# Down projection split by even and odd rows: operand sums stored by the up projection, weight residues shared by VectorE and GpSimd, another product order

## The chip, the cores and the metric

The kernel runs on one core of a Trainium2 chip. Its time is device microseconds of one execution, compared by the median of several. Every wait named below is a wait on a semaphore; the engines (TensorE, VectorE, ScalarE, GpSimd, and SyncE, which issues most DMAs) each work through a queue of their own in the order in which the program was written.

## The reference

Three blocks are run one after the other on a sequence of 1024 rows of 1024 columns. Each has a mixer (an LRU with a convolution; mLSTM, retention and RWKV-7; gated delta networks with spatial gating), then an output projection and a feed-forward part. Only the last two parts matter here:

```python
# blocks 1 and 3, hidden width 4096
x = x + mix @ w_out
ff = jnp.square(jax.nn.relu(rms_norm(x, gain) @ w_ff1))
x = x + ff @ w_ff2
# block 2, hidden width 2816
x = x + (jax.nn.silu(h @ w_gate) * (h @ w_up)) @ w_down
```

All of it is float32.

## The kernel before, in words

`back` (L532) does the output projection, the up projection and the down projection of one block, and is called once for each of the three blocks. Activations are kept transposed: 128 features on the partitions, 1024 positions along the free dimension. A float32 product is made of three TensorE products of rounded operands: high by high, high by low, low by high. "High" is a copy that ScalarE rounds (`ring_hi` L721 for weights, `quad_hi` L772 for activations), "low" is the residue, the value less its high part (`ring_lo` L899 on GpSimd for weights, `quad_lo` L1192 on VectorE for activations).

A **pair** is two tiles of 128 outputs. Instead of eight block products, a pair is made by a scheme of seven, named P1 to P7, as in Strassen and Winograd: the weights of the pair are split into four blocks (two tiles by two halves of the reduction), the activations into four (two halves of the reduction by two halves of the positions, 512 each). Four weight blocks are *mixed* by additions on VectorE (`mix` L1020 to L1033, 128x512 each, for P5, P6, P7 and P3); the seven activation operands, quads of 128x2048, are four of the blocks and three sums of them. One product is 4 x 3 matmuls of 512 columns. Results go to PSUM banks: P1, P6 and P7 of a pair use the same bank one after the other, P5 and P3 another. So P6 has to wait until P1's result has been read.

The **up projection** has 16 pairs (22 in block 2) and keeps its seven activation operands. ScalarE copies P1, P6 and P7 from PSUM (`snaps`), VectorE adds (`up_step` L1069, lines L1092 to L1109) and applies the norm with ReLU, or with the gate (L1115, L1117); in block 2 it also forms the product (L1123). SyncE stores the hidden rows to DRAM (`tiles_out`).

The **down projection** has a longer reduction. It is cut in chunks of eight hidden rows (three chunks, in block 2 two) with four pairs each, and a last rest of eight (six) rows that is done by plain products (`product` L206), whose residues `rest_hi` (L807), L1188 on VectorE and L927 on GpSimd make. VectorE adds each result to `h` (`down_step` L1134, `add` L1128). Each change of chunk needs seven new activation operands. Where a chunk starts after pair L, they are made during pairs L and L+1 (`quads_of`), each as soon as the last product with the old one is over: loads of 1 MB from DRAM into four buffers `c.xs` (three of which are loaded twice), three subtractions on VectorE in pair L-1 (L1200, L1204, L1208), one on GpSimd (L919), seven high copies on ScalarE, six residues on VectorE and one on GpSimd (L923). The sums need both halves of the reduction, which are rows 0 to 3 and 4 to 7 of a chunk.

The order of work is written by hand. Weights' high and low blocks pass through a ring of four: block n+4 is made when product n is over. GpSimd makes all of the residues. The order of the products in a pair is `ORDER`, in the last pair `FINAL`:

```python
ORDER = ("P1", "P5", "P6", "P2", "P7", "P4", "P3")
FINAL = ("P7", "P4", "P3", "P1", "P5", "P6", "P2")
```

In the down projection VectorE's queue of a pair is, for each product, the additions of its result, then mixes for the next pair (three behind P5's addition, one behind P2's), then a residue of the change of chunk. TensorE's waits on these additions are in `seventh` (L939 to L979).

## Time and profile before

| what | value |
|---|---|
| median of 3 runs | 4364.73 us (4351.81 to 4364.96) |
| profiled execution | 4362.36 us, span 4359.5 us |
| TensorE, VectorE, ScalarE, GpSimd busy | 86%, 59%, 37%, 35% |
| granted TensorE clock, mean | 0.928 |
| pairs of block 1, 2, 3 | from 509 to 1108, 2143 to 2770, 3636 to 4238 us |
| end of the up projection in them | at 831, 2582 and 3957 us |

The span is the time from the first to the last instruction of the program. The pairs of the three blocks are 86 of equal length but for waits, and take 42% of the span. "Busy" of TensorE is modelled, since its matmuls are pipelined; where it is busy without a break, its matmuls follow on each other at the clock's rate. A wait whose releaser the profile does not know is written as "issue". The clock is given in parts of the full one, 2.4 GHz.

### The profile page before, as it was taken

What the parts mean: (1) busy time and instruction counts of PE and PEld (TensorE: products, weight loads), DVE (VectorE), ACT (ScalarE), POOL (GpSimd) and SP (SyncE); (2) the same over time, 40 slices, a digit from 0 to 9 for tenths busy, and PEclk for the clock granted to TensorE, in tenths of its full rate; (3) what the DMA queues carried; (4) which work ended last, traced back from release to release, by engine and by line L of the source; (5) the groups of instructions that cost most, each with busy time, mean ns of one, the idle gap of its engine ahead of it and who ended that gap; (6) DMA issues with size and microseconds to landing.
All of it is one profiled execution on the core that took longest, in us unless ns stands there. A gap on an engine that the chain in (4) does not pass through costs nothing. (4 is left out here: it accounts for less than half of the span.)

```text
span 4359.5 us, 46685 instructions
## 1 busy us (share of the span) xinstructions
PE 3762.1 (86%) x17658; PEld 3122.2 (72%) x17658; DVE 2593.4 (59%) x2646; ACT 1616.7 (37%) x2171; POOL 1533.9 (35%) x1110
## 2 busy tenths in 40 slices
PE   9965999888989986756999988999844979998887
PEld 8953788777778776645788867878733957887676
DVE  3677745766444556355766676544767546457753
ACT  2503444433322234244433333453244554443331
POOL 1110355666312210200354466422210514556661
PEclk9987999999999988878999999999966989999999
DMA  3310233543133322242222243222262532344331
GB/s 132 100 49 19 68 116 110 170 149 122 39 130 114 106 85 56 86 145 105 68 87 87 78 155 107 77 87 92 103 159 43 157 126 92 116 145 155 125 98 58
DMA packets 494980, 448.81 MB, mean 103 GB/s; under 512 B 102724, under 2 KB 414532, under 8 KB 494760
## 3 DMA queue, kind: packets, MB, share of 16 engines
q1 hardware_dynamic: 485400, 411.66, 30.5%
q10 hardware_dynamic: 9360, 34.21, 2.0%
q8 instruction: 139, 2.28, 0.2%
q14 instruction: 81, 0.66, 0.0%
HBM read 321.77 MB, written 124.04 MB: 102 GB/s over the span
## 5 line engine op out<-in xcount | busy, mean ns | idle before, releaser
L899 POOL TENSOR_TENSOR c_wlo<-ff_spare,c_whi 128x512 fp32r<-128x512 f32 x315 | 483.9, 1538 | 428.6 <-ACT c_whi L721 428.6
L192 POOL TENSOR_TENSOR w_wlo<-w_raw,w_whi 128x1024 fp32r<-128x1024 f32 x60 | 155.9, 2599 | 675.4 <-ACT w_whi L186 675.4
L976 PE MATMUL c_acc<-c_hi,c_whi 128*128 128x512 f32 x928 | 366.3, 395 | 27.7 <-issue 25.4
L978 PE MATMUL c_acc<-c_lo,c_whi 128*128 128x512 f32 x928 | 365.6, 394 | 0.0
L979 PE MATMUL c_acc<-c_hi,c_wlo 128*128 128x512 f32 x928 | 365.2, 394 | 0.0
L721 ACT ACTIVATE c_whi<-ff_spare 128x512 fp32r<-128x512 f32 x315 | 197.6, 629 | 405.4 <-PE c_acc L979 403.3
L976 PE MATMUL c_acc<-ff_quad,c_whi 128*128 128x512 f32 x696 | 284.5, 409 | 50.6 <-issue 27.9
L899 POOL TENSOR_TENSOR w_wlo<-ff_spare,w_whi 128x512 fp32r<-128x512 f32 x152 | 240.4, 1584 | 201.3 <-ACT w_whi L721 201.3
L1128 DVE TENSOR_TENSOR h<-h,c_acc 128x512 f32<-128x512 f32 x265 | 176.2, 681 | 216.6 <-PE c_acc L979 216.6
L192 POOL TENSOR_TENSOR c_wlo<-c_raw,c_whi 128x1024 fp32r<-128x1024 f32 (+1 forms) x53 | 129.2, 2439 | 441.2 <-ACT c_whi L186 441.2
L978 PE MATMUL c_acc<-ff_quad,c_whi 128*128 128x512 f32 x696 | 280.0, 402 | 0.0
L979 PE MATMUL c_acc<-ff_quad,c_wlo 128*128 128x512 f32 x696 | 279.5, 402 | 0.0
L976 PEld LDWEIGHTS c_acc<-c_hi,c_whi 128*128 128x128 f32 x928 | 176.8, 191 | 67.8 <-issue 28.3
L221 PE MATMUL c_acc<-c_hi,w_whi 128*128 128x512 f32 x512 | 206.4, 403 | 11.6 <-POOL w_wlo L192 11.6
L1033 DVE TENSOR_TENSOR ff_spare<-ff_spare 128x512 f32<-128x512 f32 x172 | 195.8, 1153 | 18.6 <-POOL c_wlo L899 7.7
L979 PEld LDWEIGHTS c_acc<-c_hi,c_wlo 128*128 128x128 f32 x928 | 176.9, 191 | 37.5
L978 PEld LDWEIGHTS c_acc<-c_lo,c_whi 128*128 128x128 f32 x928 | 176.7, 190 | 37.0
L222 PE MATMUL c_acc<-c_lo,w_whi 128*128 128x512 f32 x512 | 201.1, 393 | 0.0
L223 PE MATMUL c_acc<-c_hi,w_wlo 128*128 128x512 f32 x512 | 200.9, 392 | 0.0
L186 ACT ACTIVATE w_whi<-w_raw 128x1024 fp32r<-128x1024 f32 x60 | 63.5, 1058 | 365.6 <-PE c_acc L223 332.0
L976 PEld LDWEIGHTS c_acc<-ff_quad,c_whi 128*128 128x128 f32 x696 | 137.0, 197 | 85.9 <-issue 57.1
L221 PE MATMUL c_acc<-pair,w_whi 128*128 128x348 f32 (+1 forms) x512 | 177.7, 347 | 20.3 <-POOLq L166 20.3
(714 smaller groups left out, 10030.0 us busy)
## 6 DMA issues: line engine op xcount, KB each, us to landing
c_xs<-hidden SPq DMA_DIRECT2D x67, 1024.0 KB, 9.0
hidden<-h SPq DMA_DIRECT2D x76, 512.0 KB, 2.6
proj<-c_xs ACTq DMA_DIRECT2D x49, 512.0 KB, 2.6
w_raw<-in_w_in SPq DMA_DIRECT2D x48, 512.0 KB, 4.2
c_raw<-in_w_ff SPq DMA_DIRECT2D x36, 512.0 KB, 4.4
ff_spare<-in_w_ff SPq DMA_DIRECT2D x28, 512.0 KB, 5.4
h<-proj SPq DMA_DIRECT2D x25, 512.0 KB, 5.8
c_raw<-in_w_in SPq DMA_DIRECT2D x25, 512.0 KB, 3.9
```

The source lines that it names most:

```text
L186: act.activation(s.whi[b][:, 0:kt, :], raw[:, 0:kt, :], ACT.Copy).then_inc(s.hi[b], 1)
L192: pool.tensor_tensor(s.wlo[b][:, 0:kt, :], raw[:, 0:kt, :], s.whi[b][:, 0:kt, :].bitcast(F32), ALU.subtract).then_inc(s.lo[b], 1)
L221: pe.matmul(out, s.whi[b][:, k, :], x_hi, start=(k == 0), stop=False)
L222: pe.matmul(out, s.whi[b][:, k, :], x_lo, start=False, stop=False)
L223: mm = pe.matmul(out, s.wlo[b][:, k, :], x_hi, start=False, stop=(k == kt - 1))
L721: act.activation(ring(s.whi, n), weight_of(n), ACT.Copy).then_inc(s["w_up"], 1)
L899: pool.tensor_tensor(ring(s.wlo, n), weight_of(n), ring(s.whi, n).bitcast(F32), ALU.subtract)\
L976: pe.matmul(to, hi[:, k, :], q_hi[q][:, k, :], start=fresh and k == 0, stop=False, skip_group_check=not fresh)
L978: pe.matmul(to, hi[:, k, :], q_lo[q][:, k, :], start=False, stop=False, skip_group_check=not fresh)
L979: mm = pe.matmul(to, lo[:, k, :], q_hi[q][:, k, :], start=False, stop=k == HK - 1, skip_group_check=not fresh)
L1033: tt(S_[m], a_, b_, op).then_inc(s["mix"], 1)
L1128: tt(h, h, bank(p, name_), ALU.add).then_inc(s["ev"], 1)
```

## The change

What it does:

- The halves of the reduction of a chunk are its even and its odd rows. The sums of the activation operands then need only two rows that follow on each other; VectorE makes them during the up projection (`row_sums`, four subtractions of 128x512 for a row of the new layout) and SyncE stores them beside the rows (1 MB more for each). In block 2 the product of a pair goes to a buffer of its own, for two pairs by turns. At a change of chunk the operands are loaded ready; ScalarE makes the high parts and VectorE all seven residues.
- Of the weights' residues, VectorE makes P1's, P5's and P7's in pairs of the up projection and P4's, P7's, P5's and P2's in those of the down projection, but not in the first and last pair and in the two pairs at a change of chunk.
- The down projection's order is P1, P5, P2, P6, P4, P3, P7, and the last pair's P7, P4, P3, P1, P2, P5, P6. The additions and mixes follow it.
- The residues of the rest are all made by VectorE.

```diff
 ORDER = ("P1", "P5", "P6", "P2", "P7", "P4", "P3")
-FINAL = ("P7", "P4", "P3", "P1", "P5", "P6", "P2")
+DOWN = ("P1", "P5", "P2", "P6", "P4", "P3", "P7")
+FINAL = ("P7", "P4", "P3", "P1", "P2", "P5", "P6")
+BLOCK_OF = (4, 0, 1, 6, 2, 3, 7)
+DVE_UP, DVE_DOWN = ("P1", "P5", "P7"), ("P4", "P7", "P5", "P2")
...
+    spread = [p > 0 and p != pairs - 1 and p not in L and p - 1 not in L for p in range(pairs)]
+    on_dve = [spread[n // 7] and at_product[n] in (DVE_UP if n // 7 < ups else DVE_DOWN) for n in range(N)]
+    dve_to = [sum(on_dve[:n + 1]) for n in range(N)]
+    turns = [[QUAD[name_] for name_ in order[p]] for p in L]
+    rows = 2 * 4 * chunks
...
+        def half_of(tile, j, p):
+            return tile[:, HK * j:HK * j + HK, :] if p < ups else tile.rearrange("p (k two) e -> p two k e", two=2)[:, j, :, :]
+
+        def row_of(p):
+            return c.xs[2][:, (p % 2) * SEQ:(p % 2) * SEQ + SEQ] if p < rows else places(p)[1]
...
+                    if r is not None and 0 <= r < 4 * chunks:
+                        sp.wait_ge(s["tq"], 4 * r + 4)
+                        sp.dma_start(block_rows(r, 0, 4), xs[3]).then_inc(s["st_t"], 16)
+
+                def quad_in(ch, k):
+                    sp.dma_start(xs[k % 4], hid[4 * ch:4 * ch + 4, BLOCK_OF[turns[ch][k]]].rearrange("k p t -> p k t"))\
+                        .then_inc(s[f"x_in{k % 4}"], 16)
...
                 for n in range(N):
-                    p, j = divmod(n, 7)
-                    while ahead < N and before[ahead] <= n:
-                        ring_lo(ahead)
-                        ahead += 1
-                    if p in L and j == 5:
...
-                        pool.tensor_tensor(xs[0], xs[1], xs[0], ALU.subtract).then_inc(s["xt3"], 1)
-                    if p - 1 in L and j == 1:
...
-                        pool.tensor_tensor(q_lo[6], xs[1], q_hi[6].bitcast(F32), ALU.subtract).then_inc(s["xr6"], 1)
-                    if p == pairs - 1 and j < 4 and 2 * j + 1 < last_k:
...
-                        pool.tensor_tensor(xlo[k], r_tile(k), xhi[k].bitcast(F32), ALU.subtract)\
-                            .then_inc(s["r_odd"], 1)
+                    if not on_dve[n]:
+                        ring_lo(n)
...
                         if name_ == "P7":
-                            pe.wait_ge(s["ev"], E[p] + 3)
+                            pe.wait_ge(s["ev"], E[p] + 4)
...
+                    if j == 2:
+                        row_sums(p)
...
+                def row_sums(p):
+                    r = p // 2 - 1 if gated else p - 1
+                    if not 0 <= r < 4 * chunks or gated and p % 2:
+                        return
+                    b1, b2 = (row_of(p - 2), row_of(p - 1)) if gated else places(p - 1)[0:2]
+                    dve.wait_ge(*((s["hid"], p) if gated else (s["sqr"], 2 * p)))
+                    if r:
+                        dve.wait_ge(s["st_t"], 16 * r)
+                    tt(T_[0], second_half(b1), first_half(b1), ALU.subtract).then_inc(s["tq"], 1)
+                    tt(T_[2], second_half(b2), second_half(b1), ALU.subtract).then_inc(s["tq"], 1)
+                    dve.wait_ge(s["tq"], 4 * r + 1)
+                    tt(T_[1], second_half(b2), T_[0], ALU.subtract).then_inc(s["tq"], 1)
+                    dve.wait_ge(s["tq"], 4 * r + 3)
+                    tt(T_[3], first_half(b2), T_[1], ALU.subtract).then_inc(s["tq"], 1)
...
                     if j == 0:
...
                         add(p, h1, first_half, "P1", 0)
-                        if p in L:
+                    if j == 1:
+                        add(p, h2, second_half, "P5", 0)
+                        if p + 1 < pairs - 1:
                             mix(p + 1, 0)
                             mix(p + 1, 1)
...
                     if j == 2:
+                        add(p, h1, first_half, "P2", 1)
+                    if j == 3:
                         add(p, h1, second_half, "P6", 0)
-                    if j == 3:
-                        add(p, h1, first_half, "P2", 1)
-                        if p + 1 < pairs:
+                        if p + 1 < pairs - 1:
                             mix(p + 1, 3)
...
                     if j == 4:
+                        add(p, h2, first_half, "P4", 0)
...
+                    if j == 5:
+                        add(p, h1, second_half, "P3", 4)
+                        if p + 1 < pairs - 1:
+                            mix(p + 1, 2)
+                    if j == 6:
                         add(p, h2, second_half, "P7", 2)
-                        add(p, h2, first_half, "P7", 0)
...
+                        add(p, h2, first_half, "P7", 5)
...
                 def quads_of(p, j):
-                    if p + 1 in L:
-                        ch = L.index(p + 1)
...
-                            tt(xs[1], xs[1], xs[0], ALU.subtract).then_inc(s["xt"], 1)
...
-                            tt(xs[2], xs[2], xs[1], ALU.subtract).then_inc(s["xt"], 1)
...
-                            tt(xs[3], xs[3], xs[2], ALU.subtract).then_inc(s["xt"], 1)
...
+                    if p in L and 1 <= j < 5:
+                        quad_turn(L.index(p), j - 1)
+                    if p in L and j == 6:
+                        quad_turn(L.index(p), 4)
                     if p - 1 in L and j == 0:
-                        quad_lo(L.index(p - 1), 4, xs[0])
+                        quad_turn(L.index(p - 1), 5)
+                    if p - 1 in L and j == 2:
+                        quad_turn(L.index(p - 1), 6)
...
                     quads_of(p, j)
+                    for m in range(n, N):
+                        if on_dve[m] and before[m] == n:
+                            ring_lo(m)
```

## Rows read from the trace of the kernel before

**Rows 1.** The page's first part: busy time, share of the span, instructions.

```profile
PE 3762.1 (86%) x17658; PEld 3122.2 (72%) x17658; DVE 2593.4 (59%) x2646; ACT 1616.7 (37%) x2171; POOL 1533.9 (35%) x1110
```

**Rows 2.** Stretches: length, PE, PEld, DVE, ACT, POOL busy, clock, DMA, GB/s.

```profile
577.70:768.00 190.30, 190.30 (x841) 157.59 (x840) 97.02 (x101) 77.83 (x120) 99.15 (x70) 1.00 0.35 111
806.20:863.60 57.40, 44.30 (x169) 35.30 (x168) 47.52 (x31) 26.14 (x28) 42.25 (x17) 0.88 0.50 165
902.50:956.30 53.80, 42.54 (x170) 33.95 (x170) 42.02 (x30) 21.37 (x21) 38.23 (x17) 0.90 0.32 98
806.20:1050.50 244.30, 206.59 (x842) 166.45 (x841) 183.48 (x145) 86.61 (x98) 164.92 (x77) 0.93 0.42 134
2534.40:2712.80 178.40, 149.43 (x590) 119.47 (x589) 138.19 (x103) 61.66 (x72) 116.57 (x53) 0.90 0.43 138
3931.10:4180.50 249.40, 211.08 (x841) 169.73 (x840) 182.22 (x144) 87.04 (x98) 164.24 (x77) 0.91 0.41 131
2200.00:2524.00 324.00, 324.00 (x1432) 268.26 (x1431) 205.28 (x188) 116.42 (x188) 161.22 (x119) 1.00 0.27 84
```

**Rows 3.** Timeline at a change of chunk of block 1: start, length, [idle before].

```profile
924.12 4.63 POOL L919 TENSOR_TENSOR c_xs<-c_xs 128x2048 f32<-128x2048 f32 x1
924.62 6.28 DVE L1192 TENSOR_TENSOR ff_quad<-c_xs,ff_quad 128x2048 fp32r<-128x2048 f32 x1 [1.78 <-ACT ff_quad L772]
...
934.11 0.68 DVE L1128 TENSOR_TENSOR h<-h,c_acc 128x512 f32<-128x512 f32 x1
...
934.89 0.77 PE L976 MATMUL c_acc<-c_hi,w_whi 128*128 128x512 f32 x1 [4.61 <-issue]
...
937.98 7.83 DVE L1033 TENSOR_TENSOR ff_spare<-ff_spare 128x512 f32<-128x512 f32 x3
...
938.56 5.03 POOL L923 TENSOR_TENSOR ff_quad<-c_xs,ff_quad 128x2048 fp32r<-128x2048 f32 x1
...
939.29 0.45 PE L978 MATMUL c_acc<-c_lo,w_whi 128*128 128x512 f32 x1
...
946.51 0.77 PE L976 MATMUL c_acc<-ff_quad,w_whi 128*128 128x512 f32 x1 [3.81 <-issue]
```

**Rows 4.** Groups of VectorE in ten up pairs of block 1 (busy, mean ns, idle).

```profile
L1117 DVE SCALAR_TENSOR_TENSOR h<-h 128x1024 f32<-128x1024 f32 x21 | 46.1, 2194 | 1.5
L1033 DVE TENSOR_TENSOR ff_spare<-ff_spare 128x512 f32<-128x512 f32 x20 | 14.6, 732 | 5.6 <-POOL w_wlo L899 4.7 <-DVE ff_spare L1033 0.5
```

**Rows 5.** Groups over the whole span: mixes, residues of operands, their high copies.

```profile
L1033 DVE TENSOR_TENSOR ff_spare<-ff_spare 128x512 f32<-128x512 f32 x172 | 195.8, 1153 | 18.6 <-POOL c_wlo L899 7.7 <-POOL w_wlo L899 5.9 <-DVE ff_spare L1033 0.5
...
L1192 DVE TENSOR_TENSOR c_lo<-c_xs,c_hi 128x2048 fp32r<-128x2048 f32 x32 | 88.5, 2772 | 8.4 <-ACT c_hi L772 8.4
...
L772 ACT ACTIVATE c_hi<-c_xs 128x2048 fp32r<-128x2048 f32 x32 | 61.0, 1907 | 8.0 <-DMA c_xs<-hidden 7.9
```

**Rows 6.** Timeline of VectorE, two mixes of the last up pair, block 1.

```profile
815.22 1.79 DVE L1033 TENSOR_TENSOR ff_spare<-w_raw 128x512 f32<-128x512 f32 x1
817.11 0.69 DVE L1033 TENSOR_TENSOR ff_spare<-ff_spare,w_raw 128x512 f32<-128x512 f32 x1
```

**Rows 7.** DMA issues of the page: KB of each, us from issue to landing.

```profile
c_xs<-hidden SPq DMA_DIRECT2D x67, 1024.0 KB, 9.0
```

**Rows 8.** Groups of VectorE in 16 up pairs of block 2.

```profile
L1123 DVE TENSOR_TENSOR h<-h 128x1024 f32<-128x1024 f32 x15 | 21.2, 1411 | 27.0 <-ACT h L814 27.0
```

**Rows 9.** Timeline of pair 0 of block 1, VectorE's addition and TensorE's P3.

```profile
533.10 0.69 DVE L1100 TENSOR_TENSOR c_xs<-c_xs,c_acc 128x512 f32<-128x512 f32 x1
...
533.89 0.77 PE L976 MATMUL c_acc<-ff_quad,w_whi 128*128 128x512 f32 x1 [3.91 <-issue]
```

**Rows 10.** Timeline where the last pair of block 1 ends.

```profile
1106.01 3.36 POOL L927 TENSOR_TENSOR ff_edge<-c_xs,ff_edge 128x1024 fp32r<-128x1024 f32 x1
...
1109.33 4.67 POOL L192 TENSOR_TENSOR w_wlo<-w_raw,w_whi 128x1024 fp32r<-128x1024 f32 x2
...
1111.78 0.76 PE L221 MATMUL c_acc<-ff_quad,w_whi 128*128 128x512 f32 x1 [4.00 <-issue]
```

More of the change, by code:

```diff
@@ L551, in back @@
     N, total = 7 * pairs, 2 * outs
-    order = [FINAL if p == pairs - 1 else ORDER for p in range(pairs)]
+    order = [ORDER if p < ups else FINAL if p == pairs - 1 else DOWN for p in range(pairs)]
     at_product = [order[n // 7][n % 7] for n in range(N)]
@@ L577, in back @@
         xs = [c.xs[i][:, :].rearrange("p (k t) -> p k t", t=HALF_T) for i in range(4)]
+        T_ = [xs[3][:, i, :] for i in range(4)]
         r_tile = lambda k: c.xs[k // 2][:, (k % 2) * SEQ:(k % 2) * SEQ + SEQ]
@@ L592, in weight_of @@
                 return S_[MIXED[name_]]
-            return {"P1": one[:, 0:HK, :], "P2": one[:, HK:KD, :], "P4": two[:, HK:KD, :]}[name_]
+            return {"P1": half_of(one, 0, p), "P2": half_of(one, 1, p), "P4": half_of(two, 1, p)}[name_]
         def ring(t, n):
@@ L645, in chunk_in @@
                         sp.wait_ge(s["inv2"], 1)
                         sp.wait_ge(s["ev"], E[2])
-                    else:
-                        for i in (4, 6, 3, 5):
-                            sp.wait_ge(s[f"xr{i}"], QUADS_AT_FIRST[i] + ch)
-                    stored = KD * ch + KD if gated else HK * ch + HK
-                    sp.wait_ge(s["st_b"], 16 * stored)
-                    if not gated:
-                        sp.wait_ge(s["st_a"], 16 * stored)
-                    for i, (k_half, t_half) in enumerate(((0, 0), (0, 1), (1, 1), (1, 0))):
-                        quad_in(ch, i, k_half, t_half)
+                        sp.wait_ge(s["st_t"], 16 * 4 * chunks)
@@ L657, in _ @@
+                        sp.wait_ge(s["st_b"], 16 * (rows if gated else rows // 2))
+                        if not gated:
+                            sp.wait_ge(s["st_a"], 16 * rows // 2)
+                    else:
+                        for k in (3, 4, 5, 6):
+                            slot_free(ch - 1, k)
+                    for k in range(4):
+                        quad_in(ch, k)
                 for it in range(ready, KD):
@@ L1026, in mix @@
                     if m == 1:
-                        dve.wait_ge(s["mix"], 4 * p + 1)
+                        dve.wait_ge(s["mix"], mixed_by(p, 0))
                     if m == 3:
-                        dve.wait_ge(s["mix"], 4 * p + 2)
-                    a11, a12, a21, a22 = one[:, 0:HK, :], one[:, HK:KD, :], two[:, 0:HK, :], two[:, HK:KD, :]
+                        dve.wait_ge(s["mix"], mixed_by(p, 1))
+                    a11, a12, a21, a22 = (half_of(t, j, p) for t in (one, two) for j in range(2))
                     a_, b_, op = ((a21, a22, ALU.add), (S_[0], a11, ALU.subtract), (a11, a21, ALU.subtract),
@@ L1097, in up_step @@
                             dve.wait_ge(s["w_low"], 3)
-                        else:
+                        elif not gated or p > rows:
                             dve.wait_ge(s["st_b"], 16 * p)
```

184 lines of the change are left out of this document (76 added, 108 removed).

## The prediction

> **What bounds the kernel now.** I read the busy table of the page first: TensorE is busy for 86% of the span and no other engine for more than 59% [rows 1]. So a change to VectorE and GpSimd work pays only where TensorE waits for them. The second view is the table of stretches [rows 2]. Ten pairs of the up projection take 190.3 us, 19.03 us a pair or 2.72 us a product, at a granted clock of 1.00, and TensorE is busy for all of them [rows 2]. The stretches around the changes of chunk are different: 244.3 us for ten pairs in block 1, 178.4 us for seven in block 2, 249.4 us for ten in block 3 [rows 2]. Against 19.03 us a pair that is 54.0 + 45.2 + 59.1 = 158.3 us lost. This is all that the main part of the change can win. One change of chunk inside the down projection (pairs L and L+1) takes 53.8 us for two pairs, 15.7 us lost; the one at the end of the up projection 57.4 us, 19.3 us lost [rows 2]. The mean clock of these blocks is 0.90 to 0.93: after a gap of 4.61 us the matmuls start 0.43 us apart from 934.89 to 939.29, the 1.2 GHz level, against 2.72/12 = 0.23 us at full clock [rows 2, 3]; over these ten starts that is 2 us.
>
> Why TensorE waits is seen in the three queues from 924 us on. P6 of the second pair may start only when P1's addition is done, because both use one PSUM bank. VectorE does that addition at 934.11, since in front of it stands the residue of a 2048 wide operand that took 6.28 us, beside GpSimd's own 2048 wide subtraction of 4.63 us; TensorE's P6 starts at 934.89, right behind the addition [rows 3]. The second gap is the same thing: three mixes take 7.83 us beside GpSimd's 5.03 us operation (0.73 us each on the mean in the steady stretch), P6's addition comes after them, and P7 starts at 946.51 [rows 3, 4]. So the stalls are additions late in VectorE's queue, and GpSimd's long operations make them later. For a chunk VectorE does three 2048 wide subtractions (L1200, L1204, L1208) and six residues, GpSimd one of each.
>
> **The change, part by part.**
>
> *Sums made in the up projection.* Gone for each of eight chunks: three VectorE subtractions of the size of a residue (2.77 us on the mean) and GpSimd's 4.63 us one. GpSimd's 5.03 us residue goes to VectorE at some 2.8 us [rows 3, 5]. The operand stays 1 MB a quarter, 28 + 28 MB of loads as now, so landings stay near 9.0 us [rows 7]. New are four 512 wide subtractions a row, 12 + 8 + 12 rows, 128 in all, each like a mix: 0.69 us free, 1.79 us when it meets GpSimd [rows 6]. They are done while TensorE has no waits, and I price this below. New too is a store of 1 MB a row; SP issues it after the tile stores and before the weight loads two pairs on. The DMA engines are at 0.35 in the steady stretch with 2 MB a pair [rows 2], so about 0.5 with 3 MB; a weight tile is half the size of such a quad, and is issued about when a pair's P2 ends, 8 us before the next pair begins, in which they are mixed. I take nothing; a weight tile would have to land later than the 9.0 us of a quad before it cost anything.
>
> *Other product order in the down projection.* P2 comes before P6 and P7 last, so P6 comes three products after P1 (5.4 us of slack in place of 2.7) and P7 two after P6. The rest of block 1's loss (54.0 less the changes of chunk) are single waits of P7 in the pairs ahead, from P6's late addition; they go. Even and odd rows for the halves only change the step between runs of 128 columns that VectorE, ScalarE and GpSimd read; counts and sizes stay. I take nothing; no row has such a step, and the nearest bound is that a mix doubles from 0.69 us, as when contended, which the 1.1 below covers in part.
>
> *A change of chunk, walked through.* Prices: an addition 0.68, a residue of 2048 columns 2.76, a mix 1.1 (between 0.69 and 1.79) us [rows 3, 5, 6]. Time runs from the start of pair L; product j ends at 2.72(j+1). VectorE's queue: P1's addition 3.4; P5's, two mixes and residue 0 to 11.1; addition and residue 1 to 14.5; addition (P6's, before P7 starts at 16.3), mix, residue 2 to 19.1; addition and residue 3 to 22.5; addition and mix 24.3; two additions and residue 4 to 28.4; P1's addition of the next pair 29.1. P6 wants to start at 27.2 and starts at 29.1. Then residue 5 to 31.8, addition and two mixes 34.7, addition and residue 6 to 38.1, P6's addition 38.8. TensorE ends P6, P4, P3 at 37.3 and waits for 38.8 with P7: the two pairs end at 41.5 in place of 38.1. 3.4 us are lost, and the slower clock behind two gaps adds 1 to 2. I take 5.5. If all the mixes cost 1.79 and the residues 3.36 us, six and seven of them add 8.3: 12 us. ScalarE adds 1.91 us [rows 5] to at most 1.1 us a product (77.8 us for 70, all told [rows 2]): less in the down projection, where it has only weights beside, and about the 2.72 us of a product at the end of the up projection; the reloads of slots 0 to 2 start at 11.1, 14.5 and 19.1 and land 9 us later, before VectorE comes to their residues. GpSimd makes all seven weight residues there and can be held up by each of VectorE's, while only four products fit in the ring: tight, and I keep 5 us over all stages for it.
>
> At the end of the up projection the same walk has two activations of 2.2 us in the queue [rows 4]. P3 waits for P5's addition (1.5 us), and P3 of the next pair for residue 6 (3.3 us and the clock behind it): 7 us, from 5 to 14. In block 2 the product of gate and up (1.41 us, twice [rows 8]) comes on top: 10 us. There are five changes of the first kind and three of the second: 5 x 5.5 + 7 + 7 + 10 = 51.5 us remain of 158.3. Gain 107 us.
>
> *Residues on VectorE.* Three of seven in an up pair, four of seven in a down pair away from the changes, 208 in all. GpSimd is no bound there (99 of 190 us busy), so nothing is won. VectorE had 97.0 us in ten pairs of block 1 [rows 2]; four sums and three residues a pair at 0.9 us make 9.7 + 6.3 = 16.0 of 19.03. In block 2 it is 12.1 us a pair (205.3 us in 324.0 [rows 2]) and 5 operations on the mean, 16.6, but 18.4 in an even pair. There P3 waits at 16.3 for P5's addition. Ahead of it stand the product (to 6.3), three mixes, four sums, an addition, a mix and a residue, 13.3 in all at 0.69 each, and ScalarE's copy at 14.3: it is done at 15.0. At 1.15 us each, the mean of 172 mixes [rows 5], it is 18.7: 0 to 2.4 us in eight pairs, and I take 3 us for all. In blocks 1 and 3 it is 15.1, nothing (at 1.15 us 16.9: 0.6 us in 24 pairs, 14 us). In pair 0 a residue comes ahead of P5's addition, and P3 waits for that addition already (3.91 us of idle, TensorE at 533.89 behind the addition of 533.10 [rows 9]): 0.9 us in each of three stages, 2.7.
>
> Here a rule speaks against the change: each GpSimd operation that reads SBUF can hold up each VectorE one of two SBUF operands. The rows show it: a mix takes 0.69 or 1.79 us, while an addition that reads PSUM stays at 0.68 us beside GpSimd too [rows 3, 6]. The Trainium skill, SBUF — State Buffer, section "SBUF: two separate sides", calls it an exclusive lock, held for the whole instruction. The trace agrees (6.28 us beside 4.63). What it would do at its worst is the rival below.
>
> *End of the down projection.* The remaining rows' residues leave GpSimd, so that its weight residue no longer stands behind a 3.36 us one (at 1106.01, then 4.67 us for two from 1109.33); TensorE waited 4.00 us for it [rows 10]. GpSimd then needs 2.3 us behind ScalarE's half, which is due about when the last product ends or before it: 1.7 to 4 us won, and I take 3 in each of blocks 1 and 3, 6 us.
>
> **The sum.** The profiled execution took 4362.4 us with a span of 4359.5, 2.4 us under the median of 4364.7, and the latter is what I predict against. 107 + 6 - 5 - 3 - 2.7 = 102.3: 4362.4 - 102.3 = 4260, and 4262 against the median.
>
> **Rivals.**
> *A. The new queue is nearly as late.* With contended prices at each change: 5 x 12 + 14 + 14 + 17 = 105 remain, 53 won, less 5, 19 and 14 for GpSimd and the up pairs: 15 to 50 us won, 4315 to 4350. For it: VectorE still has over 25 us of work in the first of two pairs. Against it: the 6.28 and 7.83 us came from GpSimd's 4.63 and 5.03 us operations, and these are gone. 17%.
> *B. VectorE becomes the bound of the up projection (slower).* If each added operation waits for a GpSimd one and costs 1.79 us, a pair of block 1 or 3 takes 9.7 + 7 x 1.79 = 22.2 us, 3.2 more, in 24 pairs, and block 2's some 2.0 more in 18: 113 us, and with gaps at each pair the slower clock doubles some of it. That eats the 107 and gives 4370 to 4400. It begins at (19.03 - 9.7)/7 = 1.33 us an operation and turns the sign at 1.8. The mixes cost 0.73 us on the mean in the steady stretch, 1.15 over the whole span with the changes of chunk in it [rows 4, 5], and GpSimd has only four of its operations (99.2/70 = 1.4 us [rows 2]) a pair left. 7%.
> *C. It does not do what it says.* The waits move to the operand loads, or to the stored sums, and most of the 158 us stays as another wait: within 13 us of before, 4%. Operand loads that land in 9.0 us [rows 7] and are issued a pair before their use speak against it.
> The forecast has the other 72%, from 4235 (3.4 us for each change and 5 at the end of the up projection leave 32 of 158) to 4310.
>
> **Numbers.** 4262, and 4225 to 4330: below, the 4235 and some us for a GpSimd that is in VectorE's way less; above, half of A. B, C and the rest of A are left out. A measurement of this kernel can tell about 0.3% (13 us) from no change. Faster by more than that: forecast and A, 0.88; same 0.05; slower 0.07.
>
> **What would show it.** Right: TensorE's stretches at the changes of chunk shrink from 54 to 57 us to 42 to 48 for two pairs; the 1200 lines and GpSimd's 2048 wide ones are gone; up pairs stay at 19.0 us; VectorE's busy time rises by some 250 us, GpSimd's falls by 400; the wait of 4.00 us at the end becomes about 1. Wrong: up pairs over 19.3 us, or gaps over 4 us left behind VectorE's additions.

## The result, and the profile after

The changed kernel took 4217.0 us in the median of four runs (4216.6 to 4217.2), against 4363.6 us for the kernel before: a ratio of 0.967, 95% interval 0.965 to 0.969. The forecast was 4262 us with a range from 4225 to 4330; the result is 8 us below it. The profiled execution's span fell from 4359.5 to 4215.4 us, so 144.1 us were won where the sum said 102.3.

The page of the changed kernel, its busy times, the traffic and two of the DMA issues (KB of each, us from issue to landing), against [rows 1, 7]:

```profile
PE 3710.3 (88%) x17658; PEld 3087.9 (73%) x17658; DVE 2728.3 (65%) x2977; ACT 1617.3 (38%) x2171; POOL 1113.3 (26%) x875
...
HBM read 321.77 MB, written 157.60 MB: 114 GB/s over the span
...
c_xs<-hidden SPq DMA_DIRECT2D x67, 1024.0 KB, 8.5
hidden<-c_xs SPq DMA_DIRECT2D x32, 1024.0 KB, 5.4
```

VectorE did 135 us more, not the 250 that were forecast, GpSimd 421 us less. Part of the difference is that the mixes became shorter: their largest group [rows 5] fell from 1.15 to 0.85 us on the mean, 51 us in all. The operands still land in under 9 us, in spite of the stores of the sums (32 of 1 MB).

The stretches that answer to [rows 2], with the same columns; first ten up pairs of block 1, then the ten, seven and ten pairs around the changes of chunk in blocks 1, 2 and 3, and seventeen up pairs of block 2:

```profile
574.00:764.40 190.40, 190.40 (x842) 157.66 (x841) 154.38 (x171) 77.84 (x120) 54.35 (x40) 1.00 0.55 166
802.50:1005.40 202.90, 195.28 (x842) 159.49 (x841) 155.68 (x158) 86.95 (x98) 108.56 (x52) 0.98 0.51 161
2477.30:2623.80 146.50, 136.59 (x589) 110.98 (x588) 113.93 (x108) 61.72 (x72) 75.61 (x38) 0.99 0.52 168
3840.10:4043.00 202.90, 195.31 (x841) 159.48 (x840) 155.65 (x157) 87.03 (x98) 108.56 (x52) 0.98 0.50 161
2134.60:2458.30 323.70, 323.70 (x1430) 268.03 (x1429) 257.61 (x271) 116.19 (x187) 95.78 (x68) 1.00 0.35 109
```

An up pair still takes 19.04 us in all three blocks with TensorE busy throughout, although VectorE's share there went from 51% to 81%. The 244.3 + 178.4 + 249.4 us around the changes became 202.9 + 146.5 + 202.9, and the clock there rose from 0.90 to 0.93 up to 0.98 or more. Of the 158.3 us lost, 38.5 are left.

VectorE's queue in the second pair of the change that answers to [rows 3] (the pair starts at 905.10), and the two starts of TensorE that still wait in it:

```profile
905.78 2.78 DVE L1219 TENSOR_TENSOR c_lo<-c_xs,c_hi 128x2048 fp32r<-128x2048 f32 x1
...
911.38 2.28 DVE L1219 TENSOR_TENSOR ff_quad<-c_xs,ff_quad 128x2048 fp32r<-128x2048 f32 x1
913.59 0.67 DVE L1150 TENSOR_TENSOR h<-h,c_acc 128x512 f32<-128x512 f32 x1
914.18 2.76 DVE L1219 TENSOR_TENSOR ff_quad<-c_xs,ff_quad 128x2048 fp32r<-128x2048 f32 x1
...
917.47 2.88 DVE L1036 TENSOR_TENSOR ff_spare<-ff_spare 128x512 f32<-128x512 f32 x2
...
920.87 2.28 DVE L1219 TENSOR_TENSOR ff_quad<-c_xs,ff_quad 128x2048 fp32r<-128x2048 f32 x1
923.07 0.68 DVE L1150 TENSOR_TENSOR h<-h,c_acc 128x512 f32<-128x512 f32 x1
```

```profile
914.36 0.47 PE L979 MATMUL c_acc<-c_hi,w_whi 128*128 128x512 f32 x1 [0.90 <-issue]
...
923.84 0.47 PE L979 MATMUL c_acc<-ff_quad,w_whi 128*128 128x512 f32 x1 [1.08 <-DVE h L1150]
```

P1's addition (913.59) still comes behind residues and P6's (923.07) behind two mixes and a residue, but no operation is longer than 3.4 us, and the waits are 0.90 and 1.08 us where they were 4.61 and 3.81 [rows 3]. Neither is followed by a product at the 1.2 GHz level (matmuls 0.43 us apart, a slow product from here on).

Where the 144.1 us came from, by starts and ends of TensorE's rows in the two profiled executions (the terms of the sum beside them):

| part | won | forecast |
|---|---|---|
| changes of chunk, 158.3 to 38.5 us | 119.8 | 107 |
| pair 0 of each block (and 0.5 in pair 1) | 3.1 | -2.7 |
| up pairs of block 2; GpSimd's ring | 0 | -3; -5 |
| behind the pairs, the first 384 plain matmuls (93.7 to 87.0 us in blocks 1 and 3, 0.4 in block 2) | 13.8 | 6 |
| stretches that the change does not touch | 7.4 | 0 |

### The profile page after: what moved, and what is told of

It reads as the page before. It is cut to its first block and busy times, and to the rows that moved or that the text cites. A ratio compares the mean times of both kernels' runs of the same rounds, so it can differ in the third digit from the quotient of the medians.

```text
span 4215.4 us, 46865 instructions
## 1 busy us (share of the span) xinstructions
PE 3710.3 (88%) x17658; PEld 3087.9 (73%) x17658; DVE 2728.3 (65%) x2977; ACT 1617.3 (38%) x2171; POOL 1113.3 (26%) x875
## 3 DMA queue, kind: packets, MB, share of 16 engines
q8 instruction: 139, 2.28, 0.2%
## 5 line engine op out<-in xcount | busy, mean ns | idle before, releaser
L921 POOL TENSOR_TENSOR c_wlo<-ff_spare,c_whi 128x512 fp32r<-128x512 f32 x200 | 322.0, 1611 | 573.9 <-ACT c_whi L755 573.6
L979 PE MATMUL c_acc<-ff_quad,c_whi 128*128 128x512 f32 x696 | 275.7, 396 | 18.4 <-DVE ff_quad L1219 5.5
L981 PE MATMUL c_acc<-ff_quad,c_whi 128*128 128x512 f32 x696 | 274.0, 394 | 0.0
L921 POOL TENSOR_TENSOR w_wlo<-ff_spare,w_whi 128x512 fp32r<-128x512 f32 x99 | 162.8, 1646 | 273.2 <-ACT w_whi L755 273.1
L221 PE MATMUL c_acc<-c_hi,w_whi 128*128 128x512 f32 x512 | 205.9, 402 | 12.3 <-POOL w_wlo L192 12.3
L979 PE MATMUL c_acc<-c_hi,w_whi 128*128 128x512 f32 x448 | 174.6, 390 | 4.1 <-issue 4.1
L502 DVE TENSOR_TENSOR c_xs<-c_acc,c_xs 128x1024 f32<-128x1024 f32 x33 | 40.4, 1225 | 207.3 <-PE c_acc L223 198.1
```

Of the source, the lines that this page charges most:

```text
L221: pe.matmul(out, s.whi[b][:, k, :], x_hi, start=(k == 0), stop=False)
L502: dve.tensor_tensor(sliced(stg[b][:, 0:T], T), acc(b), sliced(g.inv[:, 0:T], T), ALU.mult)\
L921: pool.tensor_tensor(ring(s.wlo, n), weight_of(n), ring(s.whi, n).bitcast(F32), ALU.subtract)\
L979: pe.matmul(to, hi[:, k, :], q_hi[q][:, k, :], start=fresh and k == 0, stop=False, skip_group_check=not fresh)
L981: pe.matmul(to, hi[:, k, :], q_lo[q][:, k, :], start=False, stop=False, skip_group_check=not fresh)
```

## The experiments

All medians are of four runs, beside runs of the kernel before on the same chip (4363 to 4365 us). Since single parts are worth about 0.3%, I also compare stretches of the profiled executions: from the first start to the last end of the pairs' matmuls in blocks 1, 2 and 3, the first 384 plain matmuls behind them in blocks 1 and 3, and the time from the pairs of block 1 to those of block 2. The sums of the pairs have a scatter of their own: pair 0, where eight of these kernels have the same code and the same queues, took 26.9 or 28.5 us in a block, according to which of the products behind its two waits were slow, so three blocks can differ by up to 4.8 us for no other reason.

| kernel | median, us | ratio to before (95%) | pairs 1, 2, 3 | behind | 1 to 2 |
|---|---|---|---|---|---|
| before | | | 598.6, 626.5, 602.3 | 93.7 | 1035.7 |
| changed | 4217.0 | 0.967 (0.965 to 0.969) | 555.2, 594.1, 555.3 | 87.0 | 1024.4 |
| changed, again | 4220.0 | 0.967 (0.966 to 0.969) | 555.1, 593.5, 555.3 | 87.0 | 1027.8 |
| order undone | 4231.0 | 0.969 (0.968 to 0.971) | 558.6, 596.5, 561.6 | 87.0 | 1025.3 |
| sharing undone | 4235.4 | 0.971 (0.969 to 0.972) | 559.4, 598.6, 559.8 | 87.0 | 1023.9 |
| rest undone | 4232.1 | 0.970 (0.968 to 0.971) | 555.3, 594.0, 553.6 | 92.9 | 1035.0 |
| all three undone | 4256.9 | 0.976 (0.974 to 0.977) | 562.2, 599.1, 562.1 | 92.9 | 1038.3 |
| one residue on GpSimd | 4225.5 | 0.968 (0.966 to 0.970) | 556.7, 594.0, 554.7 | 87.0 | 1023.5 |
| before, GpSimd's two moved | 4340.8 | 0.994 (0.993 to 0.996) | 594.8, 617.5, 596.0 | 93.8 | 1036.0 |
| sums doubled | 4230.1 | 0.969 (0.968 to 0.971) | 558.7, 601.1, 554.2 | 87.0 | 1027.8 |
| sums trebled | 4314.1 | 0.988 (0.986 to 0.990) | 586.8, 621.3, 587.3 | 87.0 | 1030.1 |
| queue order | 4214.4 | 0.966 (0.964 to 0.967) | 553.3, 590.2, 553.5 | 87.0 | 1029.6 |
| queue order and pair 0 | 4189.9 | 0.960 (0.958 to 0.962) | 543.3, 582.4, 543.3 | 87.0 | 1033.0 |

### The product order undone

```diff
-DOWN = ("P1", "P5", "P2", "P6", "P4", "P3", "P7")
+DOWN = ORDER
```

with the additions and mixes of `down_step` in the order of before.

> The changed kernel with one part undone: the products of the down projection in the order of before (P6 third, P7 fifth, P3 last), with its additions and mixes; sums and shares stay. Theory (the slack of three products after P1 is a smaller part of the gain): in the changed kernel P1's addition in the second pair of a change is done at 914.26, 9.2 us after the pair's start at 905.10, and P6 would want to start after 5.4 us: 3.7 us of wait in place of 0.9; P7 then stands behind a residue, an addition and three mixes (914.3 + 2.8 + 0.7 + 4.0 = 921.8) while TensorE is through with P2 at 919.7: 2.1 us more. With the slower clock behind two longer gaps 4 to 5 us more at each of eight changes: 4250 to 4260 us. Rival 1 (the order is most of the gain): 70 us more, 4285 or above. Rival 2 (the order is worth nothing once the long operations are gone): 4217 to 4225 us.

Measured 4231.0 us, between the theory and rival 2 and nearer to the latter. The pairs took 12.1 us more: 17.9 us more at the five changes in the down projection, 2.4 us less at the three ends of the up projection, and 3.1 us less in pair 0, which is its scatter. So the order is worth 3.6 us at a change of the down projection, near the 4 to 5 that I had priced, and nothing at the ends. It is not in the place that I had priced either: at the changes of the down projection P6 does not wait at all, but P7 of both pairs does, and behind such a wait the clock can cost 1.7 us more (the first pair then takes 23.1 us, 2.4 us of wait in it). The wait of the first pair, TensorE's row:

```profile
896.30 0.47 PE L979 MATMUL c_acc<-ff_quad,w_whi 128*128 128x512 f32 x1 [2.25 <-DVE h L1150]
```

### The sharing of weight residues undone

```diff
-DVE_UP, DVE_DOWN = ("P1", "P5", "P7"), ("P4", "P7", "P5", "P2")
+DVE_UP, DVE_DOWN = (), ()
```

> The changed kernel with all weight residues on GpSimd. Theory (the sharing is worth nothing): GpSimd made all seven of a pair without one wait of TensorE in the up pairs of before; up pairs stay at 19.04 us, down pairs too, and the time within 6 us of the changed kernel's, 4211 to 4223 us; VectorE's busy time falls by 208 x 0.68 = 141 us. Rival (the share frees GpSimd ahead of the changes of chunk, so that its ring is ahead when they begin): some us more at each, 4230 us or above.

Measured 4235.4 us, 13.2 us of it in the pairs: the theory fell and the rival's number held. But the mechanism is not a GpSimd ring that is late; TensorE waits for VectorE, in the last product of the second pair (P7 at 928.05, 2.17 us in place of 1.08). The timeline there, GpSimd's, VectorE's and TensorE's rows:

```profile
923.92 1.29 POOL L921 TENSOR_TENSOR w_wlo<-ff_spare,w_whi 128x512 fp32r<-128x512 f32 x1 [1.00 <-ACT w_whi L755]
...
923.99 3.37 DVE L1219 TENSOR_TENSOR ff_quad<-c_xs,ff_quad 128x2048 fp32r<-128x2048 f32 x1
...
928.05 0.47 PE L979 MATMUL c_acc<-ff_quad,w_whi 128*128 128x512 f32 x1 [2.17 <-DVE h L1150]
```

A weight residue for the pair behind, now GpSimd's, begins 0.07 us before VectorE's last operand residue and makes it 3.37 us long where it was 2.28. Of the 13.2 us 8.7 are such waits at the five changes in the down projection, with a slow product behind two of them, 1.7 are in pair 0 and 1.0 at block 2's end of the up projection. In the steady up pairs of blocks 1 and 3, as expected, nothing changes; in block 2 every second one takes 0.1 or 0.3 us more, 1.8 us in all.

### The rest's odd residues back on GpSimd

```diff
-                        for k in (2 * j, 2 * j + 1):
+                        for k in (2 * j,):
...
+                    pool.tensor_tensor(xlo[k], r_tile(k), xhi[k].bitcast(F32), ALU.subtract).then_inc(s["r_odd"], 1)
```

> The changed kernel with the odd rows' residues of the rest back on GpSimd. Theory (the whole gap of 4.0 us and the slow clock behind it were that residue): the gap is back in blocks 1 and 3, and the first 384 plain matmuls take 93 us there in place of 87: 13 us more, 4228 to 4232 us. Rival (the gap alone, as forecast, 3 us each): 4222 to 4224 us. Rival (another thing of the change took the gap away, such as the last pair's order): 4217 us.

Measured 4232.1 us; the 384 plain matmuls took 92.9 us in blocks 1 and 3 (93.7 before), 5.9 us more each. GpSimd's rows and TensorE's:

```profile
1062.89 3.36 POOL L937 TENSOR_TENSOR ff_edge<-c_xs,ff_edge 128x1024 fp32r<-128x1024 f32 x1
1066.21 4.68 POOL L192 TENSOR_TENSOR w_wlo<-w_raw,w_whi 128x1024 fp32r<-128x1024 f32 x2
...
1068.66 0.47 PE L221 MATMUL c_acc<-ff_quad,w_whi 128*128 128x512 f32 x1 [4.01 <-issue]
```

That is [rows 10] once more. The theory holds: all of the gap was that residue, and the 2 us beyond it are the slower matmuls behind. (The median is 15 us above the changed kernel's, the two blocks give 11.8 of them.)

### One operand's residue on GpSimd

```diff
-                    if p - 1 in L and j == 2:
-                        quad_turn(L.index(p - 1), 6)
...
+                    if p - 1 in L and j == 5:
+                        pool.tensor_tensor(q_lo[q], xs[2], q_hi[q].bitcast(F32), ALU.subtract).then_inc(s[f"xr{q}"], 1)
```

> The changed kernel with the seventh operand's residue of each change of chunk (128x2048) back on GpSimd, between its weight residues of the sixth and seventh product. Theory (the long operations of GpSimd were what made the changes slow): GpSimd is through with its three weight residues at 919.8 in the changed kernel, its 2048 wide residue took 5.0 us before, so the last product waits from 921.5 to about 925, 3.3 us in place of 1.1, and a weight residue of 1.3 us behind it and the clock: 4 to 6 us more at each of eight changes, 4250 to 4265 us, with mixes beside it again over 1.5 us each. Rival (the queue of VectorE is all that counts, and loses 2.3 to 2.8 us of work at each change): the waits of 1.1 us (down) and 1.8 to 3.7 us (end of the up projection) go, 4200 to 4212 us.

Measured 4225.5 us (4214 to 4232) and 1 us more in the pairs: between the two, so neither. Both mechanisms are there and cancel, in different places: the three ends of the up projection became 6.4 us shorter, the five changes in the down projection 10.3 us longer (pair 0 was 3.1 us shorter by its scatter). VectorE's and GpSimd's rows in the first change in the down projection of block 1:

```profile
913.48 2.76 DVE L1224 TENSOR_TENSOR ff_quad<-c_xs,ff_quad 128x2048 fp32r<-128x2048 f32 x1
...
914.05 6.65 POOL L936 TENSOR_TENSOR ff_quad<-c_xs,ff_quad 128x2048 fp32r<-128x2048 f32 x1
...
916.16 0.67 DVE L1155 TENSOR_TENSOR h<-h,c_acc 128x512 f32<-128x512 f32 x1
916.76 4.50 DVE L1041 TENSOR_TENSOR ff_spare<-ff_spare 128x512 f32<-128x512 f32 x1
...
920.67 1.73 POOL L921 TENSOR_TENSOR w_wlo<-ff_spare,w_whi 128x512 fp32r<-128x512 f32 x1
```

The two engines take turns. GpSimd's operation is recorded from 914.05, while VectorE's runs to 916.24; what is left of its 6.65 us after that is 4.46. A mix recorded from 916.76 ends at 921.26, 0.56 us after GpSimd's operation. The addition at 916.16, which reads PSUM, takes its 0.67 us in between. This is the rule of the Trainium skill, SBUF — State Buffer, section "SBUF: two separate sides": whoever comes first has the shared port for a whole instruction, and the other stands still. The trace agrees, to 0.6 us. So a mix paid 3.8 us, VectorE was spared a residue of 2.3 us, and P7 waited 2.2 us in place of 1.1.

### The kernel before, without GpSimd's long operations

```diff
-                        pool.tensor_tensor(xs[0], xs[1], xs[0], ALU.subtract).then_inc(s["xt3"], 1)
...
-                        pool.tensor_tensor(q_lo[6], xs[1], q_hi[6].bitcast(F32), ALU.subtract).then_inc(s["xr6"], 1)
...
+                            tt(xs[0], xs[1], xs[0], ALU.subtract).then_inc(s["xt3"], 1)
...
+                        quad_lo(L.index(p - 1), 6, xs[1])
```

> The kernel before with its two 2048 wide operations of GpSimd at each change of chunk (a subtraction of 5.25 us, a residue of 5.03 us on the mean) done by VectorE. Theory (GpSimd's long operations are the smaller part: they stretch VectorE's, 6.28 and 7.83 us, but VectorE now has two more of 2.3 to 2.8 us): P1's addition comes about 1 us earlier, P6's about 2, 3 us for each of eight changes with the clock: 20 to 30 us of the 144, 4333 to 4343 us. Most of the gain of the changed kernel is then that VectorE's subtractions are gone from the changes and the operations of GpSimd with them. Rival 1 (the stretching is nearly all of it): 70 us or more gained, 4290 or below. Rival 2 (VectorE's own length is all of it): slower, by up to 3 us a change, 4364 to 4385 us.

Measured 4340.8 us, 24 us faster than before, inside what the theory gave; the pairs gave 19.1 of them. VectorE's rows that answer to the 6.28 and 7.83 us of [rows 3]:

```profile
920.21 2.29 DVE L1183 TENSOR_TENSOR ff_quad<-c_xs,ff_quad 128x2048 fp32r<-128x2048 f32 x1 [1.78 <-ACT ff_quad L772]
...
926.93 3.35 DVE L1214 TENSOR_TENSOR c_xs<-c_xs 128x2048 f32<-128x2048 f32 x1
...
935.07 3.70 DVE L1024 TENSOR_TENSOR ff_spare<-ff_spare 128x512 f32<-128x512 f32 x3
938.70 2.28 DVE L1183 TENSOR_TENSOR ff_quad<-c_xs,ff_quad 128x2048 fp32r<-128x2048 f32 x1
```

6.28 became 2.29 and 7.83 became 3.70 us, but the subtraction (3.35) and the residue (2.28) moved into the same queue take most of it back. In the change shown they take nearly all of it: P1's addition came later, not 1 us earlier as I had expected, so P6 waited 5.12 us where it was 4.61, P7 3.38 where it was 3.81, and the two pairs are 0.4 us shorter. More was won at the three ends of the up projection, 11 us. Ending the stretching, with all the work kept, is a sixth of the gain; what was needed was that the work leave the change of chunk.

### Sums doubled and trebled

```diff
+                    for i in range(4) if r > 2 else ():
+                        tt(xs[i // 4][:, i % 4, :], second_half(b1), first_half(b1), ALU.subtract)
```

and the same with `range(8)`.

> The changed kernel with four more subtractions of 128x512 on VectorE beside the four sums of each row from the fourth row on (9 + 5 + 9 rows), their results not used: 2.8 us more in such a pair. Theory (rival B of the prediction begins beyond this): VectorE is busy 15.4 of 19.04 us a pair in block 1, 18.2 with them; at most some tenths of a us of wait a pair: 4217 to 4225 us. Rival (VectorE's queue is already tight at P5's addition, and each added us is a us of wait): 23 pairs x 2.8 = 64 us more, 4270 to 4290 us.

> The same with eight more: 5.5 us more in such a pair, results not used. Theory: VectorE has 15.4 + 5.5 = 20.9 of 19.04 us and becomes the bound in blocks 1 and 3: 1.9 us a pair in 18 pairs; in block 2 only every second pair has sums and the next one takes up some of it, 1 to 3 us in 5 pairs: 35 to 50 us, and the slower clock behind each wait on top: 4255 to 4300 us. Rival (each added us is a us of wait): 23 x 5.5 = 127 us, 4340 us or above. If it stays at 4217 us, VectorE was not near a bound at all.

Measured 4230.1 and 4314.1 us, 5 and 14 us above what the theories allowed. With four more operations a pair of blocks 1 and 3 gets 0.2 to 0.5 us longer, and every second pair of block 2 gets a wait of 1.30 us, so rival B begins there at a load of less than 2.8 us beyond the change's own. With eight, P3 waits 2.4 us for P5's addition in each such pair of blocks 1 and 3 and 3.7 us in block 2. From one start to the next these waits are 65 us, where the theory had 35 to 50, and the clock adds 31 us. Three pairs in a row of block 1, each with the same wait, with the columns of [rows 2]:

```profile
617.60:639.60 22.00, 19.61 (x86) 15.91 (x85) 19.81 (x25) 7.67 (x12) 5.89 (x4) 0.99 0.41 124
639.60:662.90 23.30, 20.91 (x86) 16.83 (x85) 19.79 (x25) 7.67 (x12) 5.87 (x4) 0.93 0.53 158
662.90:685.90 23.00, 20.61 (x86) 16.61 (x85) 19.80 (x25) 7.67 (x12) 5.88 (x4) 0.94 0.44 134
```

VectorE is at 19.8 us of work in a pair of 22 to 23.3, so it is never full. No order could bring such a pair under 19.8 us, 0.8 us above a steady one; what is lost beyond that is its order, the sums standing ahead of P5's addition, and the clock. That another order would win it back was not run.

### What is left: the order of the queue

```diff
+TURNS_UP = {(0, 1): (0,), (0, 2): (1,), (0, 4): (2, 3), (1, 0): (5,), (1, 1): (4,), (1, 2): (6,)}
+TURNS_DOWN = {(0, 1): (0,), (0, 2): (1,), (0, 3): (2,), (0, 4): (3,), (1, 0): (4,), (1, 1): (5, 6)}
```

(pair of the change and product : operand residues behind it), and the two mixes of the second pair behind P6's addition.

> The changed kernel with another order in VectorE's queue alone at the changes of chunk: the fifth residue goes behind P1's addition of the second pair, the sixth and seventh behind P5's, and the two mixes there behind P6's; at the end of the up projection the third residue goes behind P5's addition, and the sixth, fifth and seventh follow on P1's, P5's and P2's additions of the next pair. No operation more or less. Theory (what is left at the changes is additions and residues that are late in VectorE's queue alone): the waits of 0.9 and 1.1 us in the five changes of the down projection go (2.5 us each), at the end of the up projection 1.8 + 1.8 us with the clock (7.5 us, twice) and 2.8 + 1.5 + 3.7 us (10.8 us) become under 2 us each: 25 to 38 us less than the changed kernel, 4180 to 4192 us. Rival (VectorE has too much work there in any order, the wait comes back at the next product or at a mix for the pair after): within 6 us of the changed kernel, 4211 to 4223 us, or above.

Measured 4214.4 us, 7.6 us less in the pairs (1.6 of them pair 0's scatter): inside the rival's range, and the theory's 25 to 38 us did not come. P6's wait is gone in the down projection, P7's became 1.2 us (1.1 in the changed kernel). At the end of the up projection the wait moved one residue on, to P3, VectorE's and TensorE's rows:

```profile
833.11 3.13 DVE L1224 TENSOR_TENSOR ff_quad<-c_xs,ff_quad 128x2048 fp32r<-128x2048 f32 x1
836.16 0.67 DVE L1152 TENSOR_TENSOR h<-h,c_acc 128x512 f32<-128x512 f32 x1
836.76 2.75 DVE L1224 TENSOR_TENSOR ff_quad<-c_xs,ff_quad 128x2048 fp32r<-128x2048 f32 x1
...
839.65 0.77 PE L981 MATMUL c_acc<-ff_quad,w_whi 128*128 128x512 f32 x1 [3.91 <-DVE ff_quad L1224]
```

The residue of 833.11 is that of P7, which TensorE needs last; P3's stood behind it. So the order was wrong at one place, and the next kernel swaps the two.

### Queue order and pair 0

```diff
+TURNS_UP = {(0, 1): (0,), (0, 2): (1,), (0, 4): (2, 3), (1, 0): (5,), (1, 1): (6,), (1, 2): (4,)}
...
+                snaps(0)
                 act.wait_ge(s.done[1], outs + 1)
...
+                    if n == 4:
+                        norm_root()
...
+                            last_low(HK)
...
+                            for k in range(HK + 1, KD):
+                                last_low(k)
+                            for m in range(4):
+                                mix(1, m)
```

> The changed kernel with the other queue order at the changes of chunk, in which P3's residue now comes ahead of P7's in the first one, and pair 0 put in order: ScalarE copies P1's result before it makes the fifth operand's high part, and P7's before the root of the norm; VectorE does P2's and P5's additions among the seventh operand's four residues and the four mixes for pair 1 behind them. No operation more or less. Theory (TensorE's waits in pair 0 and at the changes are the order of the queues): pair 0 goes from 28.6 to 21 to 23 us in each block, 17 to 23 us; the first change of chunk gives 2 us more in each block than the queue order alone, whose pairs took 7.6 us less than the changed kernel's: 4180 to 4192 us. Rival (in pair 0 the waits come back behind the mixes for pair 1, or in pair 1): 4200 to 4215 us.

Measured 4189.9 us, 0.960 (0.958 to 0.962) of before, where the changed kernel run with it had 0.967 (0.966 to 0.969): 30 us faster than it, faster than both kernels, as the theory said. Pair 0 and the second pair of the first change, with the columns of [rows 2]:

```profile
507.50:529.30 21.80, 21.52 (x90) 16.17 (x89) 21.10 (x20) 18.32 (x23) 11.13 (x5) 1.00 0.55 180
816.30:838.20 21.90, 19.88 (x85) 15.46 (x84) 21.55 (x18) 9.83 (x11) 13.36 (x6) 1.00 0.75 246
```

21.8 us where pair 0 took 28.5, and 21.9 where the second pair took 26.4 with the queue order alone. Some of pair 0's waits came back in pair 1, which takes 1.1 us more in block 1. VectorE is busy for 21.55 of the 21.9, so no order of the same work in this pair can give more; whether some of it could move into the pair before was not run.

### All three small parts undone, and the changed kernel again

> The changed kernel with three of its parts undone at once (the down projection's product order of before, all weight residues on GpSimd, the odd rows' residues of the rest on GpSimd): what is left of the change is the sums made and stored in the up projection, the operands loaded ready, and all seven operand residues on VectorE. Alone, undoing these parts cost 12 us (order), 13 us (sharing) and 12 us (rest) in the stretches of the pairs and behind them. Theory (the parts add up, and the sums are the change): 4217 + 12 + 13 + 12 = 4254 us, 4248 to 4265 us, so some 105 of 144 us are the sums. Rival (they lean on each other: with all weight residues on GpSimd and the old order the waits at the changes come back): 4275 us or above.

Measured 4256.9 us, and that it is near the sum of 4254 is in part luck: in the pairs the two parts cost 18.8 us together in place of 25.3, and the stretches that no part touches took some 10 us more in this execution. The order and the sharing lean on each other: with the old order, where P7 is not the last product, the ten pairs at the changes in the down projection took 219.3 us without the sharing and 220.8 with it, so it is worth nothing there. Against the kernel before, this kernel has 104.0 of the 122.8 us won in the pairs. The sums are the change, together with the operand residue that leaves GpSimd with them: what the sums give without that was not run.

> The changed kernel once more, as it is. It is to show how far the stretches that the change does not touch differ from one execution to the next: between the pairs of block 1 and those of block 2 the kernels so far took 1023.5 to 1030.1 us (without the gap at the end of the pairs). Theory (the 4.9 us that the changed kernel was faster in the unchanged mixers of block 2 are such a difference): 4217 us within 5 us, and the stretch anywhere from 1023 to 1030 us. Rival (it belongs to the changed kernel): the stretch again at 1024.4 within 0.3 us.

Measured 4220.0 us, and 1027.8 us for the stretch from block 1's pairs to block 2's. Over all kernels, and without the 5.9 to 6.8 us behind the pairs, it took 1023.5 to 1033 us. The 4.6 us that the changed kernel seemed to win there are such a difference, and no part of the change.

## Why the prediction was right or wrong

**Right: what bounds, and the walk.** TensorE waited for additions late in VectorE's queue, and taking work out of it won the time. The walk of a change held product by product. From the start of pair L (886.10 in the changed kernel) it had VectorE through residue 0 at 11.1, residue 1 at 14.5, residue 2 at 19.1, residue 3 at 22.5, P1's addition of the next pair at 29.1 and P6's at 38.8 us. Measured: 10.8, 14.2, 19.2, 22.5, 28.2 and 37.6. The last us came from additions that start 0.60 us apart behind one another, not 0.68, and from residues of 2.28 us where GpSimd had nothing.

**The step that failed: 5.5 us for each change in the down projection.** It was 3.4 us of waits and "1 to 2" for the clock (5.5 is already over the top of that). Measured are 2.5 us. The waits, from the start that was due to the one that came, are 1.06 and 1.24 us in place of 1.9 and 1.5, about the last us of the walk at both (the profile's idle times for them are 0.90 and 1.08). The remaining 0.2 us is the clock's: the product behind has its matmuls 0.234 to 0.238 us apart in place of 0.227, and is not a slow one. Five times 3.0 is 15 us of the miss. I had given the short waits the clock price of waits of over 4 us [rows 3]. The trace of before had three waits of 1.0 us in the down projection, all with a product at full clock behind them; that could have been read:

```profile
987.31 0.47 PE L976 MATMUL c_acc<-ff_quad,w_whi 128*128 128x512 f32 x1 [0.97 <-DVE h L1128]
...
2648.07 0.47 PE L976 MATMUL c_acc<-ff_quad,c_whi 128*128 128x512 f32 x1 [0.96 <-DVE h L1128]
...
4115.97 0.47 PE L976 MATMUL c_acc<-ff_quad,c_whi 128*128 128x512 f32 x1 [0.97 <-DVE h L1128]
```

**Right in sum, in part by luck: the ends of the up projection.** Priced at 7, 7 and 10 us, they took 7.5, 7.5 and 10.7. The two waits were the ones foreseen, P3's for P5's addition and the next P3's for the last residue, in the changed kernel's block 1:

```profile
820.81 0.47 PE L979 MATMUL c_acc<-ff_quad,w_whi 128*128 128x512 f32 x1 [1.84 <-DVE h L1105]
...
840.88 0.47 PE L979 MATMUL c_acc<-ff_quad,w_whi 128*128 128x512 f32 x1 [1.85 <-DVE ff_quad L1219]
```

But the second had been priced at 3.3 us. The two waits are 4.0 us from start to start in place of 4.8, and both have a slow product behind them, 3.5 us in place of 2.2: two errors that cancel.

**Mis-sized: the end of the down projection.** 3 us a block for a wait of 4.0: I left 1 us for GpSimd's weight residue, but ScalarE's half is ready in time and the first plain matmul follows on the last product without a gap, and I left out the slow matmuls behind the gap. It was 6.7 us in each of blocks 1 and 3 (undone: 5.9).

**Nothing, and one wrong in sign: GpSimd, block 2, pair 0.** The 5 us for GpSimd's ring and the 3 us for block 2's even pairs were nothing. In pair 0 a residue of 0.68 us did move ahead of P5's addition, but the residue that GpSimd then no longer makes had stood in the way of the seventh operand's: four pieces take 4.81 us, in place of the 5.84 of the kernel before and of the kernel with the sharing undone. I counted what VectorE gets, not what it stops waiting for. The same error made me expect nothing from the sharing, which is worth 13 us in the pairs, 9 of them at the changes in the down projection.

**Rival A** had the waits of the contended prices; they did not come. **Rival B** was rightly small: up pairs at 19.04 us. It began at 1.33 us for each added operation, and the added ones of block 1 took 0.90: 0.69 a residue, 1.06 a sum. VectorE's groups in ten up pairs, one of the residues' and those of the four sums, with the columns of [rows 4]:

```profile
L1223 DVE TENSOR_TENSOR w_wlo<-ff_spare,w_whi 128x512 fp32r<-128x512 f32 x25 | 17.2, 686 | 7.9 <-ACT w_whi L755 7.9
L1145 DVE TENSOR_TENSOR c_xs<-h,c_xs 128x512 f32<-128x512 f32 x10 | 16.8, 1683 | 0.3
...
L1140 DVE TENSOR_TENSOR c_xs<-h 128x512 f32<-128x512 f32 x10 | 12.1, 1210 | 4.9 <-ACT h L841 4.9
...
L1141 DVE TENSOR_TENSOR c_xs<-h 128x512 f32<-128x512 f32 x10 | 6.8, 679 | 0.0
L1143 DVE TENSOR_TENSOR c_xs<-h,c_xs 128x512 f32<-128x512 f32 x10 | 6.8, 679 | 0.0
```

Two of the four sums stand in GpSimd's way and wait, two don't. 

**Rival C** had nothing for it: loads land in 8.5 us.

**Of the 41.8 us missed,** 13 are the changes of chunk, 8 the ends of the down projection, 8 the two terms for GpSimd and block 2, 6 pair 0, and 7 stretches that the change does not touch. The small terms that I took off for caution all lay on the same side. The range's lower end left most of them off, but it still held 3.4 us for each change and 3 us for each end of the down projection. Without the last 7 us the result would have been at its edge.

## What to carry to other kernels

When TensorE waits for one short operation, read what stands ahead of it in that engine's queue, and ask which of it can be done in a stage where that engine has room; here 104 of 123 us came with moving four small subtractions a row there, which took three long ones on VectorE and GpSimd's long ones out of the changes. Count an operation moved between VectorE and GpSimd twice, once as work and once as what the other stops waiting for. Add every wait's clock penalty only where rows show it, and order a queue by when each result is needed: that gave another 30 us without one operation less.

## What the runs showed of the hardware

- VectorE's operations with two SBUF operands and GpSimd's take turns whole: one recorded as 6.65 us ran 4.46 once VectorE was through, and a mix that was recorded as 4.50 us ended 0.56 us after GpSimd. Additions of 128x512 that read PSUM took 0.67 to 0.69 us beside any of them, in all thirteen profiled executions.
- The same wait can cost nothing more or 1.7 us more. In the trebled sums a wait of 2.4 us was followed by P3 at full clock in one pair and at the 1.2 GHz level (its matmuls 0.43 us apart) in the two others, over and over (22.0, 23.3, 23.0 us). A wait of 1.84 us at the end of the up projection was followed by a slow product in the changed kernel and by a fast one in block 1 of the doubled sums. Counted over the pairs of the thirteen executions: of 145 waits under 1.8 us (90 of them from 0.9 to 1.2) none was followed by a slow product, of 140 from 1.8 to 3 us 91 were, of 67 longer ones 65.
- Unchanged code took 1023.5 to 1033 us between blocks 1 and 2 in thirteen profiled executions. A comparison of single executions of this kernel is no better than that.
